# Sums of the layer input h for the gate products: h stored whole and its quarters loaded, instead of added up from two halves

## The chip, the cores and the metric

One core of one Trainium2 chip runs the whole program in one launch. The metric is device time in microseconds; 910.93 us before, the median of 3 runs. The core has five engines that run their own instruction streams and wait for each other on semaphores: PE (TensorE, matrix products), ACT (ScalarE), DVE (VectorE), POOL (GpSimd) and SP (SyncE). In this program SP only issues transfers, POOL issues some from software as well, and 16 DMA engines carry them.

## The reference, cut to what matters

A decoder layer on 512 tokens of 1024 features. One normalised input `h` feeds three causal mixers, and a sigmoid gate per branch and channel merges them.

```python
h = rmsnorm(x, norm_mix_pre[layer])
(a_q, ..., c_q, c_k, c_v, mg) = jnp.split(h @ w_in[layer], split_points, axis=-1)
o_a = nsa_mixer(a_q, ...)
o_b = gla_mixer(b_q, ...)
o_c = moba_mixer(c_q, c_k, c_v, rel_c)
g = jax.nn.sigmoid(mg).reshape(b, s, N_BRANCHES, D_MODEL)
merged = (g[:, :, 0] * (o_a @ w_branch_a[layer])
          + g[:, :, 1] * (o_b @ w_branch_b[layer])
          + g[:, :, 2] * (o_c @ w_branch_c[layer]))
x = x + rmsnorm(merged @ w_out[layer], norm_mix_post[layer])
```

A SwiGLU FFN of the same kind follows. The change lies in how `mg`, the 3072 gate logits of `h @ w_in`, is made, and beside the heads of `nsa_mixer` and `moba_mixer`.

## The kernel before

**Products.** Everything is float32. An operand is split into a high part in a shorter format (`fp32r`) and a low part, the rest; a product is three matmuls, low by high, high by low, high by high (`three`, lines 2550 to 2552). The high part is a copy on ACT (`hi`, line 1450, for weights; `w_hi` <- `w_raw`), the low part a subtraction on DVE (`lo`, line 1860; `w_lo` <- `w_raw`, `w_hi`) or, early, on POOL.

**h.** The input is loaded feature-major into `xT` (8 blocks of 128 features by 512 tokens). DVE's `normal(k)` (line 1849) makes each block the normalised h, counted by `hn_ready`; ACT copies the high part into `hh`, and DVE subtracts the low part into `hl`, counted by `h_lo`. After that h exists as `hh` and `hl`, and the place of `xT` is written again: by DVE's `kd` (line 2071) and by POOL's memset of `state`, both of the GLA stage, and later by others.

**Stages.** From 0 to about 227 us the kernel projects h with `w_in`, one weight chunk after another (chunk c lies in raw slot c % 4, its split parts in slot c % 2; `fetch(c)` on SP loads it). From about 227 to 462 us it runs the heads, and from there the branch and output projections and the FFN. The change lies in the second stage, but for one store and two waits near 45 to 65 us.

**Units.** The heads are cut into 96 units of some 2.4 us (one branch, one head, one tile of 128 queries), written out by `attention_pe`, `attention_act`, `attention_dve`, and loops of SP and POOL over the same u. At step u:
- PE makes the scores of unit u (two matmuls, lines 1048 and 1049), transposes the probabilities of unit u-6 (line 1057; it waits for POOL's `s_prob` and for `t_lo` of unit u-7, which is DVE's `pTl`), multiplies unit u-8 with its values (lines 1074, 1076) and then does the share of the gate logits that belongs to u.
- DVE adds bias and takes minima of the scores (`sc` <- `bank`, `fullb`, line 904), subtracts `pTl` (line 931), runs `h_sums(u)`, and last the low part of a weight whose high part ACT made one unit earlier.
- ACT takes the exponential (line 738), copies `pTh`, copies a finished gate tile out, makes the high part of an h sum where one is due, and last the high part of a weight (`HIGH_AT`: at u = 5, 9, 13, 17 and so on while plain tiles last).
- POOL scales the probabilities (line 1328) and issues the last two of 16 transfers that prepare weight sums in HBM (`gate_sums(1, 6)` at u = 2, an HBM copy, and `gate_sums(1, 7)` at u = 6, an HBM copy that adds).
- SP issues what the unit needs, strictly in order: the bias band of the head after next, fetches of weight chunks, stores of gate tiles.

**Gate logits.** Units 0 to 31 do 8 plain tiles of 128 channels by 512 tokens, four units each, out of `hh` and `hl`. Tile f lies in PSUM; ACT copies it to `gl_out` at u = 4f+5 (lines 766, 767) and SP stores it from there at u = 4f+6 (line 1236). There is one `gl_out`, so the copy of tile f waits for the store of tile f-1. Tile 7 is copied at u = 32 (`U_PAIRED`, lines 706 to 709). From unit 32 on, 16 more tiles are made as 8 pairs, with seven products of half size each for a pair (Strassen's scheme, `GATE_OPS`). Their right operands are quarters of h (features 0-511 or 512-1023 by tokens 0-255 or 256-511) and four sums of quarters: s1, s2 and s4, which have places of their own (`hs`), and s3, which is made in `h21` and replaces the quarter that nothing reads any more (`hh` and `hl` [0:4, tokens 256-511]). A pair's outputs are gathered in `gl_left(q)` and `gl_right(q)`; for odd q these are `gl_out` and the right half of a raw slot.

**Making the sums.** `h_sums(u)` on DVE first adds high and low of four quarters, and then combines them: 

```
u = 7, 8, 12, 19   h_whole: a quarter = hh + hl
u = 11             s1 = quarter(0-511, late) - quarter(512-1023, late)
u = 15             s2 = s1 - quarter(0-511, early)
u = 16             s3 = quarter(0-511, early) - quarter(0-511, late), into h21
u = 20             s4 = quarter(512-1023, early) + s2
u = 23, 24, 27     low parts of s1, s2, s4;   u = 35: low part of s3
```

ACT makes the high parts of s1, s2, s4 at u = 13, 18, 22 (line 772) and that of s3 at u = 33 (line 775). The places of the sums are those of the MoBA keys and values, which SP has stored to HBM just before (lines 1194 and 1198, counted by `xT_in[2]`).

Of the kernel before, what the change touches and what calls it, by code (L numbers as in the profile page):

```python
# [226 lines left out]
def program(nc, wpack, small_d, rows_d, mask_d, x_d, xt_d, pre_d, out_d):  # L227
    ctx = ExitStack()
    with ctx:
# [97 lines left out]
        h_full = at(16, "h_full", [P, KD, SEQ])  # L327
# [373 lines left out]
        def attention_act(sa, hi):  # L701

            sa.wait_ge(near_out, 32)
            for u in range(STEPS):
                q, r = divmod(u - U_PAIRED, UNITS_PER_PAIR)
                if u == U_PAIRED:
                    sa.wait_ge(w_used, C_PAIRED)
                    sa.wait_ge(gl_stored[0], 16 * 4)
                    sa.activation(gl_out[:, :], gate_bank(G_PLAIN - 1)[:, :], ACT.Copy).then_inc(gl_copied, 1)
                if r == 1 and 0 <= q < G_PAIRS:  # L710
                    if q == 0:
                        sa.wait_ge(part_sum, 3)
                    elif q == 1:
                        sa.wait_ge(gl_stored[1], 16 * 4)
# [6 lines left out]
                elif r == 3 and 0 <= q < G_PAIRS:  # L721
                    if q == 0:
                        sa.wait_ge(pv_done, head_units(1)[1] + 1)
                    elif q == 1:
                        lo_split(sa, C_PAIRED - 1)
                    else:
                        sa.wait_ge(gl_stored[1], 16 * (3 + q))
# [40 lines left out]
                if u in (13, 18, 22):  # L768
                    n = (13, 18, 22).index(u)
                    name = ("s1", "s2", "s4")[n]  # L770
                    sa.wait_ge(part_sum, (1, 2, 4)[n])
                    sa.activation(hs_hi[name][:, :, :], hs[name][:, :, :], ACT.Copy).then_inc(tx_hi, 1)
                elif u == U_PAIRED + 1:
                    sa.wait_ge(w_used, C_PAIRED)
                    sa.activation(hh[:, 0:4, 256:512], h21[:, :, :], ACT.Copy).then_inc(tx_hi, 1)
# [58 lines left out]
        def attention_dve(ve, link, lo, stacked_low):  # L834
            early, late = slice(0, 256), slice(256, 512)

            def h_whole(to, rows, tokens):
                link(ve.tensor_tensor(to[:, :, :], hh[:, rows, tokens].bitcast(F32), hl[:, rows, tokens].bitcast(F32),
                                      ALU.add))

# [5 lines left out]
            def h_sums(u):  # L846

                first, second = slice(0, 4), slice(4, 8)
                if u == 7:
                    ve.wait_ge(xT_in[2], 64)  # L850
                    h_whole(h21, first, late)
                elif u == 8:
                    h_whole(h_other, second, late)
                elif u == 11:
                    ve.tensor_tensor(hs["s1"][:, :, :], h21[:, :, :], h_other[:, :, :], ALU.subtract).then_inc(part_sum, 1)
                elif u == 12:
                    ve.wait_ge(part_sum, 1)
                    h_whole(h_other, first, early)
                elif u == 15:
                    ve.tensor_tensor(hs["s2"][:, :, :], hs["s1"][:, :, :], h_other[:, :, :], ALU.subtract).then_inc(part_sum, 1)  # L860
                elif u == 16:
                    ve.tensor_tensor(h21[:, :, :], h_other[:, :, :], h21[:, :, :], ALU.subtract).then_inc(part_sum, 1)
# [2225 lines left out]
```

## Time and profile before

| | before |
|---|---|
| median of 3 runs | 910.93 us (910.92 to 911.74) |
| profiled execution, its own time | 911.08 us |
| span of the profiled execution | 909.3 us |
| mean granted TensorE clock | 0.998 |
| PE busy | 898.3 us, 99% of the span |
| DVE busy | 686.8 us, 76% |
| ACT busy | 513.9 us, 57% |
| POOL busy | 206.8 us, 23% |
| moved by DMA | 171 MB, 188 GB/s over the span |

The profile is of one execution. Its span runs from the first to the last instruction; the execution's own time is 1.8 us longer, for what lies before and behind. Matmuls are pipelined and their drawn ends are modelled: the drawn intervals of neighbours overlap, so "99% busy" does not say that PE never stands, and the time between two starts says more than the drawn duration. An entry such as `[0.38 <-DVE pTl L931]` behind an instruction is idle time of its engine before it, and the instruction that ended the wait.

### The profile page before, as it was taken

What the parts mean: (1) busy time and instruction counts of PE and PEld (TensorE: products, weight loads), DVE (VectorE), ACT (ScalarE), POOL (GpSimd) and SP (SyncE); (2) the same over time, 40 slices, a digit from 0 to 9 for tenths busy, and PEclk for the clock granted to TensorE, in tenths of its full rate; (3) what the DMA queues carried; (4) which work ended last, traced back from release to release, by engine and by line L of the source; (5) the groups of instructions that cost most, each with busy time, mean ns of one, the idle gap of its engine ahead of it and who ended that gap; (6) DMA issues with size and microseconds to landing.
All of it is one profiled execution on the core that took longest, in us unless ns stands there. A gap on an engine that the chain in (4) does not pass through costs nothing.

```text
span 909.3 us, 15326 instructions
## 1 busy us (share of the span) xinstructions
PE 898.3 (99%) x5524; PEld 803.6 (88%) x5524; DVE 686.8 (76%) x1249; ACT 513.9 (57%) x988; POOL 206.8 (23%) x208
## 2 busy tenths in 40 slices
PE   9999999999999999999999999999999999999997
PEld 8888888888888899999988888989999999988886
DVE  5998656372588688889857748868888888779776
ACT  6743345343556777878854436345555655556562
POOL 3010264444235444545520001111000100000000
PEclk9999999999999999999999999999999999999999
DMA  9456668755761255569837943476877862334562
GB/s 349 160 146 165 220 197 275 225 165 159 270 193 53 87 172 167 167 201 312 277 111 255 323 150 117 151 166 216 216 227 196 215 185 100 109 159 163 207 204 98
DMA packets 57654, 171.14 MB, mean 188 GB/s; under 512 B 6068, under 2 KB 8692, under 8 KB 56828
## 3 DMA queue, kind: packets, MB, share of 16 engines
q1 hardware_dynamic: 47404, 130.84, 41.9%
q0 software_dynamic: 9344, 35.65, 16.5%
q10 hardware_dynamic: 832, 3.67, 1.3%
q8 instruction: 45, 0.74, 0.3%
q14 instruction: 29, 0.24, 0.1%
HBM read 154.19 MB, written 53.51 MB: 228 GB/s over the span
## 4 chain that ended last, share of the span: by engine, by line
PE 85%; DVE 6%; ACT 4%; DMA 3%; issue 2%; SPq 0%; DVEq 0%; ACTq 0%
PE bank L2550 25%; PE bank L2552 24%; PE bank L2551 24%; PE bank L1057 2%; PE bank L2615 1%; DMA gate_logits<-gl_out 1%; DVE w_lo L1860 1%; ACT w_hi L1450 1%; PE bank L2569 1%; PE bank L1049 1%; PE bank L1076 1%; PE bank L1074 1%; PE bank L1048 1%; DVE sc L904 1%; DVE pTl L931 1%
## 5 line engine op out<-in xcount | busy, mean ns | idle before, releaser
L1450 ACT ACTIVATE w_hi<-w_raw 128x1024 fp32r<-128x1024 f32 (+2 forms) x124 | 106.2, 858 | 125.1 <-PE bank L2552 121.1
L1860 DVE TENSOR_TENSOR w_lo<-w_raw,w_hi 128x512 fp32r<-128x512 f32 (+2 forms) x103 | 112.5, 1093 | 37.9 <-ACT w_hi L1450 37.5
L2550 PE MATMUL bank<-h_hi,w_lo 128*128 128x512 f32 (+1 forms) x352 | 126.3, 359 | 0.0
L2552 PE MATMUL bank<-h_hi,w_hi 128*128 128x512 f32 (+1 forms) x352 | 123.6, 351 | 0.0
L2551 PE MATMUL bank<-h_lo,w_hi 128*128 128x512 f32 (+1 forms) x352 | 123.5, 351 | 0.0
L1328 POOL TENSOR_TENSOR sc<-sc,ast 128x512 f32<-128x512 f32 (+1 forms) x96 | 86.3, 927 | 112.1 <-DVE ast L926 85.5
L2552 PE MATMUL bank<-tx_hi,op_hi 128*128 128x256 f32 x288 | 81.5, 283 | 0.0
L2551 PE MATMUL bank<-tx_lo,op_hi 128*128 128x256 f32 x288 | 81.5, 283 | 0.0
L2550 PE MATMUL bank<-tx_hi,op_lo 128*128 128x256 f32 x288 | 81.5, 283 | 0.0
L738 ACT ACTIVATE sc<-sc,ast 128x512 f32<-128x512 f32 (+1 forms) x96 | 53.8, 561 | 48.5 <-DVE ast L904 48.1
L2552 PEld LDWEIGHTS bank<-h_hi,w_hi 128*128 128x128 f32 x352 | 66.4, 189 | 9.1
L2550 PEld LDWEIGHTS bank<-h_hi,w_lo 128*128 128x128 f32 x352 | 66.4, 189 | 8.4 <-issue 0.4
L2551 PEld LDWEIGHTS bank<-h_lo,w_hi 128*128 128x128 f32 x352 | 66.5, 189 | 7.9
L1321 POOL TENSOR_TENSOR w_lo<-w_raw,w_hi 128x1024 fp32r<-128x1024 f32 x22 | 52.8, 2398 | 90.8 <-ACT w_hi L1450 90.8
L2305 DVE TENSOR_TENSOR op_lo<-op_sum,op_hi 128x512 fp32r<-128x512 f32 x72 | 49.6, 688 | 20.8 <-ACT op_hi L1688 20.2
L904 DVE CUSTOM_DVE_ANT_0 sc<-bank,fullb 128x512 f32<-128x512 f32 (+1 forms) x96 | 46.4, 483 | 24.0 <-PE bank L1049 22.1
L2551 PE MATMUL bank<-h_lo,op_hi 128*128 128x256 f32 x216 | 61.1, 283 | 0.0
L2552 PE MATMUL bank<-h_hi,op_hi 128*128 128x256 f32 x216 | 61.1, 283 | 0.0
L2550 PE MATMUL bank<-h_hi,op_lo 128*128 128x256 f32 x216 | 61.1, 283 | 0.0
L1695 ACT ACTIVATE part<-bank 128x256 f32<-128x256 f32 x72 | 27.5, 382 | 58.2 <-PE bank L2552 58.1
L2550 PEld LDWEIGHTS bank<-tx_hi,op_lo 128*128 128x128 f32 x288 | 55.3, 192 | 0.0
L2551 PEld LDWEIGHTS bank<-tx_lo,op_hi 128*128 128x128 f32 x288 | 55.3, 192 | 0.0
(413 smaller groups left out, 2593.6 us busy)
## 6 DMA issues: line engine op xcount, KB each, us to landing
w_raw<-wpack SPq DMA_DIRECT2D x110, 512.0 KB, 4.7
down_sums<-wpack POOLq DMA_DIRECT2D x18, 768.0 KB, 6.8
gate_sums<-wpack POOLq DMA_DIRECT2D x12, 1024.0 KB, 8.8
dn_right<-down_sums SPq DMA_DIRECT2D x12, 768.0 KB, 4.2
w_raw<-gate_sums SPq DMA_DIRECT2D x32, 256.0 KB, 2.8
dn_right<-wpack SPq DMA_DIRECT2D x9, 768.0 KB, 4.4
w_raw<-wpack SPq DMA_DIRECT2D x24, 256.0 KB, 2.9
gl_in<-gate_logits SPq DMA_DIRECT2D x24, 256.0 KB, 5.1
```

Of the source, the lines that this page charges most:

```text
L738: sa.activation(probs(u), probs(u), ACT.Exp, bias=stat_of(u, 0), scale=-1.0, accum_out=stat_of(u, 1)).then_inc(s_exp, 1)
L904: ve.tensor_tensor_reduce(probs(u), score_bank(u)[:, 0:n], fullb[:, k % 2, 512 - n:512], -1.0, 3e38, ALU.add, ALU.min, stat_of(u, 0)).then ...
L1057: last = te.transpose(bank[2 + v % 2][:, P * (i - j):P * (i - j) + P], sc[:, H % 3, P_AT[i] + P * j:P_AT[i] + P * j + P], ident[:, :])
L1321: pool.tensor_tensor(wl[:, b, 0:n], raw[:, s, 0:n], wh[:, b, 0:n].bitcast(F32), ALU.subtract).then_inc(w_lo_pool, 1)
L1328: pool.tensor_tensor(probs(u), probs(u), stat_of(u, 2).broadcast_to([P, n]), ALU.mult).then_inc(s_prob, 1)
L1450: sa.activation(split_weights(c)[0][:, 0:n], raw[:, s, 0:n], ACT.Copy).then_inc(w_hi, 1)
L1695: sa.activation(part[:, p % 2, i, :], seven_bank(p, (0, 1, 0, 0)[i]), ACT.Copy).then_inc(part_out, 1)
L1860: ve.tensor_tensor(low[:, 0:n], raw[:, c % RAW_SLOTS, 0:n], high[:, 0:n].bitcast(F32), ALU.subtract).then_inc(w_lo_dve, 1)
L2305: ve.tensor_tensor(opl[o % RING][:, :], source, oph[o % RING][:, :].bitcast(F32), ALU.subtract).then_inc(op_lo, 1)
L2550: mm(out, ll, rh, start=start, stop=False, skip_group_check=True)
L2551: mm(out, lh, rl, start=False, stop=False, skip_group_check=True)
L2552: return mm(out, lh, rh, start=False, stop=stop, skip_group_check=True)
```

## The change

It replaces the four additions of `hh` and `hl` by transfers. SP stores h whole to HBM from `xT` (2 MB) behind `fetch(11)`, once all eight `normal` have run; DVE's `kd` and POOL's memset, which write over that place, wait for the store. At u = 6 SP waits until the MoBA keys are stored and loads the four quarters (512 KB each, 1 KB per run) to the places where the sums will be. DVE combines them at u = 15, 16, 19 and 20; nothing is left at 7, 8, 11, 12. (The sums are the same; an operand of two of them is now read from the place that the result takes.) ACT makes the high parts of s1, s2, s4 at u = 17, 21, 22 instead of 13, 18, 22. The high part of s3 moves from ACT at u = 33 to DVE at u = 32. The last plain tile is copied at u = 32 into `gl_right(1)`, the right half of a raw slot, instead of `gl_out`, and so waits for that slot's last low part instead of the store of tile 6; the waits of the pair q = 1, which uses the same two places next, change with it. The tensor name `h_full` goes.

```diff
@@ -324,7 +324,7 @@
         cvr = at(196, "cv_ring", [P, 2, NT, P], F32R)
         ck_dram = nc.dram_tensor("moba_keys", (8, P, SEQ), F32, kind="Internal").ap()
         cv_dram = nc.dram_tensor("moba_values", (8, P, SEQ), F32, kind="Internal").ap()
-        h_full = at(16, "h_full", [P, KD, SEQ])
+        h_dram = nc.dram_tensor("h_features", (P, KD, SEQ), F32, kind="Internal").ap()
         hs = {name: at(168 + 4 * n, f"h_{name}", [P, 4, 256]) for n, name in enumerate(("s1", "s2", "s4"))}
         hs_low = {name: at(168 + 4 * n, f"h_{name}_low", [P, 4, 256], F32R) for n, name in enumerate(("s1", "s2", "s4"))}
         hs_hi = {name: at(180 + 4 * n, f"h_{name}_hi", [P, 4, 256], F32R) for n, name in enumerate(("s1", "s2", "s4"))}
@@ -705,13 +705,13 @@
                 q, r = divmod(u - U_PAIRED, UNITS_PER_PAIR)
                 if u == U_PAIRED:
                     sa.wait_ge(w_used, C_PAIRED)
-                    sa.wait_ge(gl_stored[0], 16 * 4)
-                    sa.activation(gl_out[:, :], gate_bank(G_PLAIN - 1)[:, :], ACT.Copy).then_inc(gl_copied, 1)
+                    lo_split(sa, C_PAIRED - 1)
+                    sa.activation(gl_right(1), gate_bank(G_PLAIN - 1)[:, :], ACT.Copy).then_inc(gl_copied, 1)
                 if r == 1 and 0 <= q < G_PAIRS:
                     if q == 0:
                         sa.wait_ge(part_sum, 3)
                     elif q == 1:
-                        sa.wait_ge(gl_stored[1], 16 * 4)
+                        sa.wait_ge(gl_stored[0], 16 * 4)
                     elif q == 2:
                         sa.wait_ge(pv_done, head_units(3)[1] + 1)
                     else:
@@ -722,7 +722,7 @@
                     if q == 0:
                         sa.wait_ge(pv_done, head_units(1)[1] + 1)
                     elif q == 1:
-                        lo_split(sa, C_PAIRED - 1)
+                        sa.wait_ge(gl_stored[1], 16 * 4)
                     else:
                         sa.wait_ge(gl_stored[1], 16 * (3 + q))
                     gate_product(sa, len(GATE_OPS) * q + 1)
@@ -765,14 +765,11 @@
                     if f >= 1:
                         sa.wait_ge(gl_stored[(f - 1) % 2], 16 * ((f - 1) // 2 + 1))
                     sa.activation(gl_out[:, :], gate_bank(f)[:, :], ACT.Copy).then_inc(gl_copied, 1)
-                if u in (13, 18, 22):
-                    n = (13, 18, 22).index(u)
+                if u in (17, 21, 22):
+                    n = (17, 21, 22).index(u)
                     name = ("s1", "s2", "s4")[n]
-                    sa.wait_ge(part_sum, (1, 2, 4)[n])
+                    sa.wait_ge(part_sum, (1, 3, 4)[n])
                     sa.activation(hs_hi[name][:, :, :], hs[name][:, :, :], ACT.Copy).then_inc(tx_hi, 1)
-                elif u == U_PAIRED + 1:
-                    sa.wait_ge(w_used, C_PAIRED)
-                    sa.activation(hh[:, 0:4, 256:512], h21[:, :, :], ACT.Copy).then_inc(tx_hi, 1)
                 for c in HIGH_AT.get(u, ()):
                     hi(c)
 
@@ -832,12 +829,6 @@
                                  ALU.subtract).then_inc(cs_lo, 1)
 
         def attention_dve(ve, link, lo, stacked_low):
-            early, late = slice(0, 256), slice(256, 512)
-
-            def h_whole(to, rows, tokens):
-                link(ve.tensor_tensor(to[:, :, :], hh[:, rows, tokens].bitcast(F32), hl[:, rows, tokens].bitcast(F32),
-                                      ALU.add))
-
             def h_low(n, name):
                 ve.wait_ge(tx_hi, n + 1)
                 ve.tensor_tensor(hs_low[name][:, :, :], hs[name][:, :, :], hs_hi[name][:, :, :].bitcast(F32),
@@ -845,32 +836,28 @@
 
             def h_sums(u):
 
-                first, second = slice(0, 4), slice(4, 8)
-                if u == 7:
-                    ve.wait_ge(xT_in[2], 64)
-                    h_whole(h21, first, late)
-                elif u == 8:
-                    h_whole(h_other, second, late)
-                elif u == 11:
+                if u == 15:
+                    ve.wait_ge(xT_in[4], 96)
                     ve.tensor_tensor(hs["s1"][:, :, :], h21[:, :, :], h_other[:, :, :], ALU.subtract).then_inc(part_sum, 1)
-                elif u == 12:
+                elif u == 16:
                     ve.wait_ge(part_sum, 1)
-                    h_whole(h_other, first, early)
-                elif u == 15:
-                    ve.tensor_tensor(hs["s2"][:, :, :], hs["s1"][:, :, :], h_other[:, :, :], ALU.subtract).then_inc(part_sum, 1)
-                elif u == 16:
-                    ve.tensor_tensor(h21[:, :, :], h_other[:, :, :], h21[:, :, :], ALU.subtract).then_inc(part_sum, 1)
+                    ve.tensor_tensor(h21[:, :, :], hs["s2"][:, :, :], h21[:, :, :], ALU.subtract).then_inc(part_sum, 1)
                 elif u == 19:
-                    h_whole(hs["s4"], second, early)
+                    ve.wait_ge(part_sum, 2)
+                    ve.tensor_tensor(hs["s2"][:, :, :], hs["s1"][:, :, :], hs["s2"][:, :, :], ALU.subtract).then_inc(part_sum, 1)
                 elif u == 20:
                     ve.wait_ge(part_sum, 3)
                     ve.tensor_tensor(hs["s4"][:, :, :], hs["s4"][:, :, :], hs["s2"][:, :, :], ALU.add).then_inc(part_sum, 1)
                 elif u in (23, 24, 27):
                     n = (23, 24, 27).index(u)
                     h_low(n, ("s1", "s2", "s4")[n])
+                elif u == U_PAIRED:
+                    ve.wait_ge(part_sum, 4)
+                    ve.wait_ge(w_used, C_PAIRED)
+                    ve.tensor_copy(hh[:, 0:4, 256:512], h21[:, :, :]).then_inc(tx_hi, 1)
                 elif u == U_PAIRED + 3:
                     ve.wait_ge(tx_hi, 4)
-                    ve.tensor_tensor(hl[:, first, late], h21[:, :, :], hh[:, first, late].bitcast(F32),
+                    ve.tensor_tensor(hl[:, 0:4, 256:512], h21[:, :, :], hh[:, 0:4, 256:512].bitcast(F32),
                                      ALU.subtract).then_inc(tx_lo, 1)
 
             ve.wait_ge(ob_out, 32)
@@ -1167,6 +1154,9 @@
             sp.dma_start(small[:, :], small_d[:, :]).then_inc(small_in, 16)
             for c in range(N_FIRST, C_GATE + RAW_SLOTS):
                 fetch(c)
+                if c == 11:
+                    sp.wait_ge(hn_ready, KD)
+                    sp.dma_start(h_dram, xT[:, :, :]).then_inc(xT_in[3], 16)
                 if c == 14:
                     sp.wait_ge(dist_ready, 18)
                     sp.dma_start(dist_dram[:, :], dist[64:72, :]).then_inc(dist_out, 16)
@@ -1206,6 +1196,10 @@
                 if u == head_units(5)[1] + PV_LAG + 2:
                     sp.wait_ge(pv_done, head_units(5)[1] + 1)
                     moba_keys(9, own=False)
+                if u == 6:
+                    sp.wait_ge(xT_in[2], 64)
+                    for to, rows, tokens in ((h21, 0, 256), (h_other, 4, 256), (hs["s2"], 0, 0), (hs["s4"], 4, 0)):
+                        sp.dma_start(to[:, :, :], h_dram[:, rows:rows + 4, tokens:tokens + 256]).then_inc(xT_in[4], 16)
                 if u == U_PAIRED + 12:
                     sp.wait_ge(xT_in[2], 64)
                     sp.wait_ge(part_sum, 4)
@@ -1233,7 +1227,7 @@
                 f = u // 4 - 1
                 if u % 4 == 2 and 0 <= f < G_PLAIN:
                     sp.wait_ge(gl_copied, f + 1)
-                    sp.dma_start(gate_dram[f, :, :], gl_out[:, :]).then_inc(gl_stored[f % 2], 16)
+                    sp.dma_start(gate_dram[f, :, :], gl_right(1) if f == G_PLAIN - 1 else gl_out[:, :]).then_inc(gl_stored[f % 2], 16)
                 if u == N_NSA + PV_LAG + 4:
                     sp.wait_ge(s_full, N_NSA)
                     sp.wait_ge(pv_done, N_NSA)
@@ -1372,6 +1366,7 @@
                     gate_sums(*EARLY_SUMS[c])
                 if c == 6:
                     pool.wait_ge(h_lo, KD)
+                    pool.wait_ge(xT_in[3], 48)
                     pool.memset(state[:, :, :, :], 0.0).then_inc(const_ready, 1)
                 k = c - C_O
                 if 0 <= k < NT:
@@ -2068,6 +2063,7 @@
                     gla_mul(c - 6)
                 if c == 7:
                     b3 = bT[:, :].rearrange("p (n c) -> p n c", c=P)
+                    ve.wait_ge(xT_in[3], 48)
                     ve.tensor_tensor(kd[:, :].rearrange("p (n c) -> p n c", c=P),
                                      b3[:, :, P - 1:P].broadcast_to([P, 8, P]), b3, ALU.subtract).then_inc(kd_sub, 1)
                 if c == 9:
```

## Rows read from the trace of the kernel before

**Rows 1.** The page's first part: busy time, share of the span, instructions.

```profile
PE 898.3 (99%) x5524; PEld 803.6 (88%) x5524; DVE 686.8 (76%) x1249; ACT 513.9 (57%) x988; POOL 206.8 (23%) x208
```

**Rows 2.** What PE waited for: us in all, times, longest.

```profile
PE bank L1057 <- DVE pTl L931: 1.8, 7, 0.4
...
PE bank L2550 <- ACT gl_even L729: 1.1, 1, 1.1
```

**Rows 3.** PE in order of time: start, us, instruction, [idle before, releaser].

```profile
255.24 0.28 PE L1048 MATMUL bank<-ak,aqs 128*128 128x256 f32 x1
255.35 0.28 PE L1049 MATMUL bank<-ak,aqs 128*128 128x256 f32 x1
...
256.01 0.30 PE L1057 MATMUL bank<-ident,sc 128*128 128x128 f32 x1 [0.38 <-DVE pTl L931]
...
275.39 0.30 PE L1057 MATMUL bank<-ident,sc 128*128 128x128 f32 x1 [0.32 <-DVE pTl L931]
...
285.27 0.30 PE L1057 MATMUL bank<-ident,sc 128*128 128x128 f32 x1 [0.40 <-DVE pTl L931]
...
318.04 0.35 PE L2550 MATMUL bank<-h_s_hi,w_lo 128*128 128x256 f32 x1 [1.05 <-ACT gl_even L729]
```

**Rows 4.** ACT, DVE and PE in order of time, units 9 to 12.

```profile
256.52 0.59 ACT L767 ACTIVATE gl_out<-bank 128x512 f32<-128x512 f32 x1
257.00 1.05 ACT L1450 ACTIVATE w_hi<-w_raw 128x1024 fp32r<-128x1024 f32 x1
258.09 1.23 DVE L1860 TENSOR_TENSOR w_lo<-w_raw,w_hi 128x1024 fp32r<-128x1024 f32 x1 [0.74 <-ACT w_hi L1450]
259.44 0.29 DVE L931 TENSOR_TENSOR pTl<-bank,pTh 128x128 fp32r<-128x128 f32 x1
260.59 0.49 PE L1057 MATMUL bank<-ident,sc 128*128 128x128 f32 x3
```

**Rows 5.** Tile views at 240.0 and 247.6, the critical chain, POOL's timeline.

```profile
L1198 SPq DMA_DIRECT2D moba_keys<-cks x1: 370/370/370, 240.0 to 240.0; - x1
...
DMA to landing us min/median/max: 8.2/8.2/8.2
...
L1236 SPq DMA_DIRECT2D gate_logits<-gl_out x1: 326/326/326, 247.6 to 247.6; - x1
...
DMA to landing us min/median/max: 4.9/4.9/4.9
...
257.14 7.79 DMA gate_logits<-gl_out
...
256.00 0.88 POOL L1343 DMA_DIRECT2D gate_sums<-wpack  x1
```

**Rows 6.** Windows: us, busy PE, PEld, DVE, ACT, POOL, PEclk, DMA share, GB/s.

```profile
247.00:254.00 7.00, 7.00 (x42) 6.04 (x41) 5.77 (x14) 4.16 (x11) 2.74 (x5) 1.00 1.02 408
80.50:81.00 0.50, 0.50 (x4) 0.42 (x3) 0.47 (x2) 0.00 (x0) 0.00 (x0) 1.00 1.07 343
```

**Rows 7.** DVE and ACT in order of time, units 17 to 21.

```profile
278.12 1.23 DVE L1860 TENSOR_TENSOR w_lo<-w_raw,w_hi 128x1024 fp32r<-128x1024 f32 x1 [1.25 <-ACT w_hi L1450]
...
278.63 1.06 ACT L772 ACTIVATE h_s_hi<-h_s 128x1024 fp32r<-128x1024 f32 x1
...
287.35 1.23 DVE L1860 TENSOR_TENSOR w_lo<-w_raw,w_hi 128x1024 fp32r<-128x1024 f32 x1 [0.74 <-ACT w_hi L1450]
```

**Rows 8.** ACT at unit 32; DVE at units 32 and 0 us.

```profile
310.05 0.60 ACT L709 ACTIVATE gl_out<-bank 128x512 f32<-128x512 f32 x1 [2.37 <-DMA gate_logits<-gl_out]
...
311.70 0.56 DVE L904 CUSTOM_DVE_ANT_0 sc<-bank,fullb 128x384 f32<-128x384 f32 x1 [0.81 <-PE bank L1049]
...
4.44 0.47 DVE L1865 CAST w_hi<-w_raw 128x592 fp32r<-128x592 f32 x1 [3.37 <-DMA w_raw<-wpack]
```

**Rows 9.** DVE in order of time, around 44 and 60 us.

```profile
43.80 0.74 DVE L1849 SCALAR_TENSOR_TENSOR xT<-xT,pre,rrow 128x512 f32<-128x512 f32 x1
...
59.53 1.23 DVE L2071 TENSOR_TENSOR kd<-bT 128x1024 f32<-128x1024 f32 x1
```

## The prediction

> **What bounds the kernel now.** I read the profile's first part, then what TensorE (PE) waited for, then PE, ScalarE (ACT) and VectorE (DVE) in order of time through units 5 to 36, then the DMA of that stretch. PE is busy in 99% of the span [rows 1], so an edit pays only where PE visibly stands. PE's longest waits behind the start are seven on DVE's `pTl`, 1.8 us together, and one of 1.1 on ACT's `gl_even` [rows 2]. A matmul is drawn until its modelled end, while its successor starts earlier: 0.11 us later in [rows 3] where 0.28 is drawn. So a stall is the bracketed wait plus about 0.17. That gives 0.55 at unit 10 (256.01), 0.49 at unit 18 (275.39), 0.57 at unit 22 (285.27) and 1.2 at unit 35 (318.04) [rows 3]. Everything this change can win in the attention stage is about 3 us.
>
> **What it removes.** The four whole-h additions are gone and the differences sit at units 15, 16, 19 and 20. Units 7, 8, 11 and 12 lose a DVE operation each: the 0.55 of unit 10 goes. Units 15 to 20 keep as many as they had. ACT no longer makes s1's high part at unit 13 (1.06 us, the duration of its sister at 278.63 [rows 7]). There it stood ahead of the weight split on which DVE waits, so DVE's backlog into units 15 to 18 shrinks by 1.06 and the 0.49 of unit 18 goes.
>
> **What it moves to units 17 and 21.** The same 1.06 us now stands ahead of the split of unit 17, and s2's ahead of that of unit 21. DVE already stands idle for those splits, 1.25 us and 0.74 [rows 7], so it is late by the whole 1.06. Behind the first follow the DVE operations of units 19 and 20 and a PE stall that exists already (unit 22): +1.06, bounds 0.5 and 1.1. Behind the second PE barely waits today; the case that resembles it most is unit 13 before, which ended in 0.49: I take +0.6, bounds 0 and 1.06. s4's high part stays at unit 22.
>
> **Unit 32.** Before, ACT stands 2.37 us until the store of the seventh plain tile has landed and `gl_out` is free [rows 8]; then its queue runs late until PE stands 1.2 us. In the raw slot's half nothing is in flight, since the slot's last full-width tile was split long before. Third sum's high part leaves ACT too (1.05 us as a copy of that shape, by the sister in [rows 7]). On DVE, where it now stands at the end of unit 32, there is a hole of 0.81 us [rows 8]. Its price there isn't shown: a 128x592 copy from and to SBUF with the same types took 0.47 [rows 8], by width 0.81; the 1024-wide subtraction took 1.23 [rows 7]. I take 0.8, as a copy is the nearer row: it fits the hole, and the 1.2 goes. With 1.23 the two splits behind it and PE's unit 34 come 0.4 late, and 0.8 is won.
>
> **Storing h.** SP issues it behind the ninth new fetch, once the last `normal` has run (43.80 and one more of 0.74 behind it [rows 9]), at about 45.3. A 2 MB store of a like tile landed 8.2 us after issue [rows 5]: 53.5. The DVE write that now waits for it runs at 59.53 [rows 9], so it has 6 us to spare; the next fetch behind it on SP waits for a slot anyway. POOL's wait ends at h's low part, about as late. Nothing.
>
> **Loading the quarters.** This is the expensive part, and its cost isn't on DVE. At unit 6 SP waits until the keys are stored: issued at 240.0, landed 8.2 later, 248.2 [rows 5]. It then issues four loads at about 0.4 each and only then the store of the first plain tile, at 249.9 instead of 247.6 [rows 5]. Same queue, so 4 x 0.52 = 2.10 MB go ahead of it. The engines are full there: share 1.02, 408 GB/s over 247 to 254 [rows 6]. At that rate 2.10 MB are 5.1 us; in 512-byte pieces a full half microsecond moved 343 GB/s [rows 6], 6.1 us; 1 KB runs lie between, 5.6. The store landed at 247.6 + 4.9 = 252.5 [rows 5]. Now: 257.6 at least (252.5 + 5.1), and if all that filled the engines until 254 comes first, 254 + 5.6 = 259.6. POOL's adding DMA is issued at 256.0 [rows 5] and reaches the engines while the store's last packets are queued; for that I add 0.7: 260.3.
> The Trainium skill ("DMA: Bandwidth & Descriptors", Specifications) puts a core's limit to HBM at about 358 GB/s, by which 2.10 MB would be 5.9 us and the landing an estimated 0.3 later. The 408 of [rows 6] is above that limit; I keep the rows.
>
> Who waits? At unit 9 ACT copies the second plain tile into the same `gl_out`, and must wait for that store. Queued behind this wait on ACT are the split of unit 9, `exp` of unit 10 and `pTh`; DVE waits for the split, and its `pTl` lets PE transpose in unit 12. Before, the copy began at 256.52 and that `pTl` ended at 259.44 + 0.29 = 259.73, 3.21 later; PE wanted it at 260.59 [rows 4]. PE now arrives 0.55 earlier, at 260.04, so the copy may start no later than 256.83. Started at 260.3, PE stands 3.5 us. The second tile's store, behind it, is issued later too; its reader comes at unit 13, by when PE itself is 3 us later: nothing, or a second stall in the bad case below.
>
> **The sum**, against the profiled execution's 911.08: -0.55 - 0.49 + 1.06 + 0.6 - 1.2 + 3.5 = +2.9, 914.0. That execution stands 0.15 above the median 910.93: 913.8.
>
> **Rivals.** *The store meets the adding DMA.* The second tile's store, issued 1.1 us after that DMA, needed 7.79 us for 256 KB and landed at 264.9 [rows 5]. If the first tile's store has packets left when the adding DMA gets going, it shares that fate: landing 264.9, a stall of 8.1, 918.4. For it: 1 KB pieces, a full queue. Against: DMAs from software come onto full engines late. The Trainium skill (same page, Queues, rings and completion order) has each engine take turns between queues packet by packet; by that rule each small packet left would wait for a large adding one, which is this rival. No row here shows the two with a backlog.
>
> *The queue drains in time.* The landing comes before 256.83, so ACT doesn't wait and the rest nearly cancels: -0.58, 910.4. It needs 2.10 MB in 4.3 us, 488 GB/s, or other transfers that step back; no window shows that rate.
>
> *Faster.* The queue drains in time, and ACT's slack swallows the copies at units 17 and 21, as it swallowed the one at unit 18 before. It decides where DVE's splits (278.12, 287.35 [rows 7]) start no later than now. Then -0.55 - 0.49 - 1.2 = -2.24: 908.7. For it: PE has few waits at all. Against: DVE waits for exactly these splits.
>
> *It doesn't reach what it says:* DVE stands at 59.53 for the store of h, or at unit 15 for the quarters. Both have 6 us or more, so this needs a DMA twice as slow as the row; price some us.
>
> **How the numbers follow.** Forecast 0.46 (911 to 916 with its bounds), the adding DMA 0.16, drained 0.21, faster 0.15, the last 0.02. What this kernel's measurement can tell from no change is 0.2%, 1.8 us: below 909.1 is faster, above 912.7 slower. Faster 0.15; same 0.23 (drained, and the forecast's lowest edge); slower 0.62. The range 909.3 to 918.6 leaves out most of the faster case and what lies beyond the adding DMA's.
>
> **What would show it.** Right: SP's store of the first tile issued near 249.9 and landing after 257; ACT's copy of unit 9 idle "<-DMA gate_logits<-gl_out" for some us; one PE wait of 2 to 5 us at unit 12, on `pTl`; no waits at units 10, 18 and 35; longer ones at units 21 to 26; DVE's copy at unit 32 at 0.7 to 0.9. Wrong: the store landing before 256.8, no wait of ACT at unit 9, a PE wait on the weight splits in units 6 to 12, or any stall near 60 us.

## The result, and the profile after

The changed kernel took 920.12 us (median of 6 runs, 916.73 to 924.84) against 911.59 for the kernel before beside it: a ratio of 1.0095, 95% interval 1.0067 to 1.0123. The forecast was 913.8 and slower, range 909.3 to 918.6: the direction and the place were right, the size was too small by more than half. The profiled execution was the shortest of the six, 916.73 us with a span of 914.9; before it was 911.08 and 909.3.

The first part of the changed kernel's page:

```profile
PE 899.2 (98%) x5524; PEld 804.8 (88%) x5524; DVE 682.2 (75%) x1246; ACT 513.4 (56%) x987; POOL 205.3 (22%) x208
```

The longest entry of what its PE waited for (us in all, times, longest):

```profile
PE bank L1044 <- DVE pTl L918: 7.2, 8, 5.0
```

Against [rows 1] the busy times say nothing: DVE lost 4.6 us of work and the program became longer. Against [rows 2] the longest of the waits on `pTl` has grown from 0.4 us to 5.0, and the wait on `gl_even` is gone. PE in order of time shows where (start, us, instruction, idle before):

```profile
264.94 0.88 PE L1044 MATMUL bank<-ident,sc 128*128 128x128 f32 x3 [4.98 <-DVE pTl L918]
...
266.47 0.63 PE L2547 MATMUL bank<-h_lo,w_hi 128*128 128x512 f32 x1
266.90 0.63 PE L2548 MATMUL bank<-h_hi,w_hi 128*128 128x512 f32 x1
...
268.18 0.41 PE L2548 MATMUL bank<-h_hi,w_hi 128*128 128x512 f32 x1
...
286.01 0.52 PE L1044 MATMUL bank<-ident,sc 128*128 128x128 f32 x3 [0.71 <-DVE pTl L918]
291.26 0.30 PE L1044 MATMUL bank<-ident,sc 128*128 128x128 f32 x1 [0.41 <-DVE pTl L918]
301.44 0.30 PE L1044 MATMUL bank<-ident,sc 128*128 128x128 f32 x1 [0.34 <-DVE pTl L918]
```

264.94 is unit 12. With the 0.17 that a bracket leaves out the stall is 5.15. The stalls of units 10 and 18 of [rows 3] are gone; 286.01 is unit 20 (0.88, new), 291.26 is unit 22 (0.58, the one that stood at 285.27), 301.44 is unit 26 (0.51; 0.12 before). At unit 35, where 1.2 stood at 318.04, nothing is left.

The chain that ended last, through that stretch (start, us, what):

```profile
239.72 8.12 DMA moba_keys<-cks
...
249.39 1.94 SPq L1202
...
251.37 10.13 DMA gate_logits<-gl_out
...
262.08 1.06 ACT w_hi L1445
...
263.16 0.69 DVE w_lo L1855
...
264.59 0.21 DVE pTl L918
```

This is the forecast's chain, link by link: keys stored, four loads issued (the last of them at 249.39), only then the store of the first plain tile, which landed at 251.37 + 10.13 = 261.50; then ACT's weight split of unit 9, DVE's low part, `pTl`, PE. ACT's own row:

```profile
261.58 0.60 ACT L767 ACTIVATE gl_out<-bank 128x512 f32<-128x512 f32 x1 [6.65 <-DMA gate_logits<-gl_out]
```

What the forecast did not have is in the windows across and behind the stall (columns as in [rows 6]; the last but two is the granted clock):

```profile
258.00:261.00 3.00, 1.96 (x9) 1.27 (x7) 0.00 (x0) 0.00 (x0) 0.00 (x0) 1.00 1.10 334
261.00:264.00 3.00, 0.00 (x0) 0.00 (x0) 0.84 (x1) 2.20 (x5) 0.00 (x0) 1.00 1.05 226
264.00:266.00 2.00, 1.06 (x6) 1.09 (x6) 1.97 (x9) 1.33 (x4) 0.23 (x1) 0.70 1.10 266
266.00:268.00 2.00, 2.00 (x6) 1.61 (x6) 0.03 (x1) 0.63 (x3) 2.00 (x3) 0.50 0.70 256
268.00:270.00 2.00, 2.00 (x13) 1.74 (x13) 1.02 (x3) 0.41 (x1) 0.53 (x2) 0.95 0.04 16
```

PE stood still from 259.8 to 264.94. The granted clock was still 1.00 in the window up to 264; when PE went on it was 0.50, the 1.2 GHz level. Until 268.18 a matmul of 512 columns starts 0.43 after its predecessor (266.47 to 266.90) instead of 0.23. The 3.24 us from 264.94 to 268.18 would have been half as long at full clock: 1.6 us more.

DVE's rows for the smaller terms:

```profile
59.32 1.23 DVE L2067 TENSOR_TENSOR kd<-bT 128x1024 f32<-128x1024 f32 x1
...
284.23 1.23 DVE L1855 TENSOR_TENSOR w_lo<-w_raw,w_hi 128x1024 fp32r<-128x1024 f32 x1 [2.20 <-ACT w_hi L1445]
...
317.48 1.42 DVE L857 CAST h_hi<-h 128x1024 fp32r<-128x1024 f32 x1
```

And POOL's beside the last of them:

```profile
317.31 4.59 POOL L1322 TENSOR_TENSOR sc<-sc,ast 128x512 f32<-128x512 f32 x4 [6.15 <-DVE ast L913]
```

`kd` ran without a wait, 0.2 earlier than in [rows 9]. The low part of unit 17 now waited 2.20 for ACT, where [rows 7] have 1.25: the copy ahead of it cost 0.95. The high part of s3 took 1.42 on DVE, not 0.8. All of it ran beside POOL's scaling, in this profile and in every other one that has this copy. A subtraction of 128x1024 on DVE takes 1.22 in units without POOL and 1.95 to 2.02 beside it (units 16, 20 and 24 here), so 1.42 is a price with such a neighbour; what the copy takes alone, no run shows.

### The profile page after: what moved, and what is told of

Same layout as the page of the kernel before. It is cut to its first block, busy times and chain, and to the rows that moved or that the text cites. A ratio compares the mean times of both kernels' runs of the same rounds, so it can differ in the third digit from the quotient of the medians.

```text
span 914.9 us, 15326 instructions
## 1 busy us (share of the span) xinstructions
PE 899.2 (98%) x5524; PEld 804.8 (88%) x5524; DVE 682.2 (75%) x1246; ACT 513.4 (56%) x987; POOL 205.3 (22%) x208
## 4 chain that ended last, share of the span: by engine, by line
PE 85%; DVE 6%; DMA 3%; ACT 3%; issue 2%; SPq 1%; DVEq 0%; ACTq 0%
PE bank L2546 25%; PE bank L2548 24%; PE bank L2547 24%; PE bank L1044 2%; PE bank L2611 1%; DVE w_lo L1855 1%; ACT w_hi L1445 1%; DMA gate_logits<-gl_out 1%; PE bank L1063 1%; PE bank L2565 1%; PE bank L1061 1%; PE bank L1036 1%; DMA moba_keys<-cks 1%; PE bank L1035 1%; DMA w_raw<-gate_sums 1%
```

## The experiments

Three readings stood against each other. Q: the order on SP's queue makes the store late. D: the adding DMA, `gate_sums(1, 7)`, makes it late. O: the excess sits elsewhere, in the new order of ACT and DVE at units 15 to 28. A fourth, C, was that the four loads fill the DMA engines, so that the store would be late on any queue. Each run has its own neighbours of the kernel before, and the ratio is to these.

### The changed kernel once more

No edit.

> The changed kernel unaltered, for a second profile. Theory Q (queue): the store of the first plain tile stands behind the four loads on SP's queue, ACT waits for it at unit 9, PE stands at unit 12 (5.1 us in the first profile, span 914.9), and the runs of 918 to 925 us are those in which that store lands later still: this profile has a stall of 5 to 13 us at unit 12, and span minus stall minus time lost to a lower granted clock right behind it stays within 1 us of the first profile's. Rival O (order): the excess sits in the units 17 to 28, where ACT and DVE do their work in another order: then the stall at unit 12 is again near 5.1 and a slower run shows larger stalls at units 17 to 28.

918.33 us (4 runs, 916.47 to 922.71), ratio 1.0072 (1.0046 to 1.0098). Its profile is of an execution of 919.41, span 917.7. The two waits of PE, from 240 to 460 us, that are clearly longer than in the first profile:

```profile
266.42 0.88 PE L1044 MATMUL bank<-ident,sc 128*128 128x128 f32 x3 [6.40 <-DVE pTl L918]
...
442.57 0.50 PE L1035 MATMUL bank<-ckx,cqs 128*128 128x512 f32 x1 [0.75 <-DMA ck_ring<-moba_keys]
```

The stall of unit 12 grew from 5.15 to 6.57, since the store landed 11.5 us after its issue instead of 10.1. With 0.92 for a wait on the MoBA keys, which the first profile does not have, and 0.2 more at the low clock (PE goes on at 266.42, the clock is back at about 270), that is 2.5 of the 2.8 us between the two spans. So between these two profiles the length follows that store, and there is a second place of chance, which is taken up in the last experiment. The waits of units 20 to 28 are the same to 0.02 us, so O falls as the main cause. None of the longest runs was profiled. Their mean clock says something: over the ten runs of the changed kernel it falls as the time grows, from 0.997 in the three shortest (916.5 to 917.2) to 0.993 in the three longest (921.1 to 924.8). As an estimate, 0.004 of 920 us is 3.7 us of clock, so some 7 us more at the lower level, which is half; part of them passed while PE stood. That points to unit 12, as the wait for the keys came with no drop of the clock in any profile; it does not show it.

### The loads behind the store

```diff
-                if u == 6:
-                    sp.wait_ge(xT_in[2], 64)
-                    for to, rows, tokens in ((h21, 0, 256), (h_other, 4, 256), (hs["s2"], 0, 0), (hs["s4"], 4, 0)):
-                        sp.dma_start(to[:, :, :], h_dram[:, rows:rows + 4, tokens:tokens + 256]).then_inc(xT_in[4], 16)
                 if u == U_PAIRED + 12:
...
                 if u % 4 == 2 and 0 <= f < G_PLAIN:
                     sp.wait_ge(gl_copied, f + 1)
                     sp.dma_start(gate_dram[f, :, :], gl_right(1) if f == G_PLAIN - 1 else gl_out[:, :]).then_inc(gl_stored[f % 2], 16)
+                if u == 6:
+                    sp.wait_ge(xT_in[2], 64)
...
```

> The changed kernel with the four loads issued behind the store of the first plain tile instead of ahead of it. Q: the store lands at 252 to 254, ACT does not wait at unit 9, the stall of unit 12 is gone; the loads now stand ahead of the next fetch and meet the adding DMA, so the second tile's store may land 1 to 3 us later than 264.9 and cost up to 2 us at unit 16: 909.5 to 913 us. Rival C (contention of the 16 engines, whatever the order on the queue): the store still lands after 257 and the time stays above 914. Rival O: above 914 with no wait of ACT at unit 9.

914.06 us (11 runs), ratio 1.0023 (1.0014 to 1.0031): two thirds of the loss gone, and 1.1 us above the range that Q gave. The tile view of the two stores, issued at 247.6 and 255.6 (who waited for them, and issue to landing):

```profile
  ACT gl_out L767: 4.6, 1
...
DMA to landing us min/median/max: 5.3/9.2/13.1
```

PE of that run in order of time:

```profile
272.17 0.88 PE L1044 MATMUL bank<-ident,sc 128*128 128x128 f32 x3 [2.67 <-DVE pTl L918]
```

The first store landed 5.3 us after issue, at 252.9, and unit 12 has no stall. C falls by its own sign, with the reserve that this store was issued before the loads. But the second store, behind the loads and beside the adding DMA, took 13.1 us, to 268.7; now ACT waited 4.6 us at unit 13 and PE 2.84 at unit 16, with the clock at 0.50 from 272 to 274 behind it. The wait had moved on by one tile. By its letter O's sign came true as well (above 914 without a wait of ACT at unit 9), but the loss lies at unit 16 and comes by the second store.

### The adding DMA later

```diff
-GATE_SUMS_AT = {2: (1, 6), 6: (1, 7)}
+GATE_SUMS_AT = {2: (1, 6), 19: (1, 7)}
```

> The changed kernel with the adding DMA, gate_sums(1, 7), issued by POOL at unit 19 instead of unit 6; the loads stay ahead of the store. Q with the loads alone as the cause: the store lands at 257.5 to 259.5, a stall of 1 to 3 us at unit 12, no drop of the granted clock: 911 to 914 us. Rival D (the adding DMA decides): the store lands before 257, no stall at unit 12, 909.5 to 911, and the spread of the runs falls below 1.5 us from the 8 us that the changed kernel showed. If the adding DMA has no part: stall of 5 and 916 to 921 as before.

917.76 us (6 runs, 915.79 to 919.33), ratio 1.0060 (1.0047 to 1.0073). The store landed 9.2 us after its issue at 251.3, at 260.5: 1.0 earlier than in the first profile of the changed kernel and 2.5 earlier than in the second. So between these profiles the adding DMA adds 1 to 2.5 us to the landing, and the loads alone already bring it to 260.5; D as the main cause falls. Q's own numbers were missed too (a landing by 259.5, no drop of the clock, 911 to 914), and the time alone lies where the adding DMA has no part (916 to 921): its part shows in the landing only. The stall was 4.2 us, shorter than either, and yet the windows show the clock low for longer:

```profile
264.00:266.00 2.00, 1.99 (x8) 1.81 (x9) 1.06 (x5) 1.65 (x6) 1.16 (x2) 0.50 0.68 193
266.00:268.00 2.00, 2.00 (x7) 1.61 (x6) 0.00 (x0) 0.00 (x0) 1.59 (x3) 0.50 0.17 70
268.00:271.00 3.00, 3.00 (x14) 2.64 (x14) 1.04 (x3) 1.85 (x5) 0.00 (x0) 0.65 0.00 0
```

4 us at 0.50 and 3 at 0.65 are 2.0 + 1.05, some 3 us lost where the changed kernel lost 1.6. So a landing 1 us earlier hardly shows in the time: what the clock takes back does not grow with the stall.

### The loads on another queue

The loads leave SP's loop and stand in ACT's:

```diff
                 for c in HIGH_AT.get(u, ()):
                     hi(c)
+                if u == 6:
+                    sa.wait_ge(xT_in[2], 64)
+                    for to, rows, tokens in ((h21, 0, 256), (h_other, 4, 256), (hs["s2"], 0, 0), (hs["s4"], 4, 0)):
+                        sa.dma_start(to[:, :, :], h_dram[:, rows:rows + 4, tokens:tokens + 256]).then_inc(xT_in[4], 16)
```

> The changed kernel with the same four loads at the same time, but issued by ACT at unit 6 on its own queue; the store is then alone ahead on SP's. Q (the queue's order is what delays the store): the store lands at 253 to 256, ACT waits little or not at all at unit 9 (it may start until 256.8), and the time falls to 911 to 915, the second store meeting the adding DMA as in the store-first run. C (the engines' contention is what delays it, whatever the queue): the store lands after 258, a stall of 2 us or more at unit 12, 916 to 920.

912.83 us (11 runs), ratio 1.0005 (0.9994 to 1.0016). The same bytes at the same time (the first load is issued at 248.03, in the changed kernel at 247.87) and in the same order among themselves: the stores landed 5.2 and 6.7 us after issue, at 252.7 and 263.4, and ACT did not wait for either. The first store was issued at 247.51, ahead of the loads, and alone would not tell Q from C. The second does: it was issued at 256.65, while the loads were still under way on ACT's queue (they landed from 257.1 to 264) and the adding DMA had just been issued, and it took 6.7 us, less than the 7.79 of [rows 5]. That settles Q against C. What is left has another cause, in ACT's rows in order of time:

```profile
249.14 4.02 ACTq L778 DMA_DIRECT2D h_s<-h_features x2
253.21 0.40 ACT L738 ACTIVATE sc<-sc,ast 128x128 f32<-128x128 f32 x1 [4.12 <-issue]
```

Issuing the last two loads held ACT for 4 us, and PE stood 1.6 us at unit 9: 3.26 of the 4 went to the fourth load, issued with three still under way on the queue.

### Both: loads behind the store, adding DMA at unit 19

The two edits of above together.

> The changed kernel with the loads behind the first plain tile's store and the adding DMA at unit 19. Q and D together: the four loads land by 260, the second store at 260 to 263 instead of 268.7, no PE stall over 0.3 us at units 12 and 16 and no drop of the granted clock; what is left at units 22 to 35 is about 1.9 us where the kernel before has 3.9 from unit 10 to 35: 909.5 to 911.2 us, ratio 0.997 to 0.9995. Rival: the second store stays late although the adding DMA is gone, so the loads alone are too much ahead of it: stall of 1 us or more at unit 16, 912 to 914.

910.64 us (10 runs), ratio 0.9980 (0.9971 to 0.9989): the change is now faster than the kernel before. The stores landed 4.9 and 7.5 us after issue, at 252.8 and 263.4; no stall at units 12 and 16, and the granted clock stayed at 1.00 from 247 to 280. (The last load landed at 261.2, 1.2 later than expected, and the second store 0.4 later.) PE's waits from 240 to 335 us are 1.6 us in brackets, in four pieces; the largest is unit 20's, as in the changed kernel. What PE waited for in that stretch:

```profile
PE bank L1044 <- DVE pTl L918: 1.6, 4, 0.7
```

And DVE in order of time, with the same wait at unit 17:

```profile
278.01 1.23 DVE L1855 TENSOR_TENSOR w_lo<-w_raw,w_hi 128x1024 fp32r<-128x1024 f32 x1 [2.20 <-ACT w_hi L1445]
```

That is the term of units 17 and 21, in the open. What the loads themselves are worth in this version is taken up with the controls below.

### ACT's copies where it has no weight split

```diff
-                if u in (17, 21, 22):
+                if u in (18, 20, 22):
```

> As the one before, and ACT's high parts of s1, s2, s4 at units 18, 20, 22, where ACT has no weight split, instead of 17, 21, 22. The forecast's term for units 17 and 21 (1.06 and 0.6) says that this gives back up to 1.5 us; the profile of the store-first run, where only 0.24 and 0.48 us of stall stand at units 25 and 26, says 0.3 to 0.7: 909.0 to 910.5. Rival (ACT has slack there): no difference to the run before, within 0.3.

909.63 us (5 runs), ratio 0.9969 (0.9956 to 0.9981), 1.0 below the run before it; the intervals overlap, so by time alone this is not shown; the rows show it. DVE at unit 17 in order of time:

```profile
276.19 1.23 DVE L1855 TENSOR_TENSOR w_lo<-w_raw,w_hi 128x1024 fp32r<-128x1024 f32 x1 [1.25 <-ACT w_hi L1445]
```

What PE waited for from 240 to 335 us:

```profile
PE bank L1044 <- DVE pTl L918: 0.6, 2, 0.4
```

DVE waits 1.25 again, as in [rows 7], and the stalls of units 20 and 26 are gone: 1.0 of the 1.6 us in brackets. The forecast's sign for this move was right.

### The work on the sums spread

On top of that, DVE's differences at units 12, 15, 19, 23 and low parts at 24, 27, 31, and ACT's high parts at 14, 20, 24:

```diff
-                if u in (18, 20, 22):
+                if u in (14, 20, 24):
...
-                if u == 15:
+                if u == 12:
...
-                elif u == 16:
+                elif u == 15:
...
-                elif u == 20:
+                elif u == 23:
...
-                elif u in (23, 24, 27):
+                elif u in (24, 27, 31):
```

> As the run with ACT at 18, 20, 22, but the work on the sums spread: differences at units 12, 15, 19, 23, high parts at 14, 20, 24, low parts at 24, 27, 31, so that units 16 and 20, where DVE's subtraction runs beside POOL's scaling and took 2 us, are free. If DVE's backlog is what the stalls of units 22 and 26 show: those fall from 1.05 us together to 0.5 or less, 908.6 to 910.0. Rival: the stalls only move to units 14 and 26, no difference within 0.3, or DVE stands at unit 12 for loads that land after 261 and the time is over 911.

908.51 us (5 runs), ratio 0.9958 (0.9945 to 0.9970), and in a second set 908.65, ratio 0.9957 (0.9943 to 0.9971). What PE waited for from 240 to 335 us is down to one entry:

```profile
PE bank L1044 <- DVE pTl L918: 0.2, 1, 0.2
```

The stall of unit 26 had gone with the run before; here that of unit 22 goes (0.39 in brackets). What changed for DVE is the place of the differences, the last of them in the run before and in this one:

```profile
280.11 2.02 DVE L850 TENSOR_TENSOR h_s<-h_s,h_s 128x1024 f32<-128x1024 f32 x1
...
285.33 1.22 DVE L850 TENSOR_TENSOR h_s<-h_s,h_s 128x1024 f32<-128x1024 f32 x1
```

At units 16 and 20, where POOL scales at the same time, they took 1.95 and 2.02; at 15 and 23, 1.21 and 1.22. (The first one, now at unit 12, takes 1.95 beside POOL there, without a stall behind it.) So the stall of unit 22 is read as DVE's backlog from there. ACT's copies moved in the same edit, and the run does not separate the two. Whole h loaded early enough allows this order, as the differences no longer wait for additions; whether the additions, spread likewise, would gain as much was not tried.

The second set, expected:

> The run with the work spread once more, for more executions and as the neighbour of the one above: 907.9 to 909.5 us, ratio 0.994 to 0.9975.

### Unit 32 alone, and two controls

The kernel before with only the edits of unit 32, as in the diff of the change at `U_PAIRED`, `gl_right(1)` and the pair q = 1:

> The kernel before with only the edits of unit 32: the last plain tile copied into the raw slot's half, third sum's high part on DVE. Forecast's term: PE's stall of 1.2 us at unit 35 goes and the copy on DVE takes 0.7 to 0.9 us within a hole: 1.0 to 1.4 us faster (ratio 0.9985 to 0.9989). Rival: the copy takes 1.2 us as the subtraction of that shape does and half of the gain goes to unit 34: 0.4 to 0.8 faster.

911.10 us (12 runs), ratio 0.9989 (0.9981 to 0.9998): 0.8 us under its neighbours. PE's wait on `gl_even` is gone as forecast. The copy on DVE took 1.42 us here too, and part of it reached PE: from one and the same matmul near 240 us to one near 333 PE takes 92.89 us in the kernel before and 92.02 here, 0.9 less and not 1.2, and the missing 0.3 lies in small delays between 314 and 316, up to unit 34. So the gain is that of the rival, 0.4 to 0.8, rather than the forecast's 1.0 to 1.4.

The kernel before with only the adding DMA at unit 19, and with that and unit 32; the diffs are those of above:

> Control: the kernel before with only the adding DMA moved from unit 6 to unit 19. There no load of h is ahead of the plain tiles' stores and ACT does not wait at units 9 and 13, so by Q nothing changes: within 0.5 us of the kernel before. Rival: moving that DMA is itself the gain of the 910.6 run, then 1 to 2 us faster.

> Control: the kernel before with the edits of unit 32 and the adding DMA at unit 19, but with h's quarters still added up on DVE. If loading the quarters is worth what the forecast gave it (0.55 at unit 10 and 0.49 at unit 18, less what units 17 and 21 give back), this run stays at the 0.8 us that the edits of unit 32 gave (ratio 0.9985 to 0.9995), some 0.5 to 1 us above the run with the loads behind the store (0.998). Rival: loading is worth nothing even there, and this run too comes to 0.998 or less.

912.01 us, ratio 1.0003 (0.9994 to 1.0012), and 911.31 us, ratio 0.9991 (0.9982 to 1.0000). Moving that DMA is worth nothing by itself; it matters only where loads stand ahead of a store. With h still added up the gain stops at that of unit 32, while the run with the loads behind the store came to 0.9980. The two intervals overlap, and the rows do not give that difference to the loads. The stretch of PE's starts from 240 to 333 us, one profile each:

| version | us |
|---|---|
| the kernel before | 92.89 |
| only the adding DMA at unit 19 | 92.66 |
| unit 32 and the adding DMA, h added up | 91.96 |
| loads behind the store, adding DMA at 19 | 92.17 |
| and ACT's copies at 18, 20, 22 | 90.58 |
| and the work spread (two profiles) | 89.82, 89.81 |

The first two rows differ by 0.2 where nothing should. In the simple version loading the quarters is worth nothing in this stretch: units 17 and 21 take back what units 10 and 18 give. Only with ACT's copies moved is it 1.4 under the additions, and with the work spread 2.1.

### The other place of chance

```diff
-                elif u == N_NSA + PV_LAG + 8:
+                elif u == N_NSA + PV_LAG + 19:
```

The second 1 MB load of the GLA output, from unit 80 to 91, on the version with the work spread.

> As the run with the work on the sums spread, and the second 1 MB load of the GLA output, which stands ahead of the MoBA keys of unit 88 on SP's queue, issued at unit 91 instead of 80. In most profiles of this study, the controls without loads of h among them, PE stands 0.3 to 1.4 us there for ck_ring. If that load's place causes it, the wait goes and the time falls by 0.5 to 1.2 us below the run beside it. Rival: the keys are late for another reason (their own wait for the head before), then within 0.3 us of it.

907.22 us (5 runs, 907.05 to 908.15), ratio 0.9944 (0.9930 to 0.9958), against 908.65 of its neighbour: 1.4 less, a little more than expected. The intervals overlap, though four of the five runs lie below the shortest of the neighbour's. What PE of the neighbour waited for from 400 to 460 us, and this run's does not:

```profile
PE bank L1035 <- DMA ck_ring<-moba_keys: 0.8, 1, 0.8
```

The load of the keys that PE waited for landed 7.3 us after its issue in the neighbour and 3.6 in this run. The wait stood in most profiles of this study with 0.3 to 1.4 us, in the first control too, where nothing of h is loaded: again a small load that PE needs behind a large one that nobody needs yet, on the same queue. It is absent from some profiles with the old place as well (the first of the changed kernel and the store-first run), so its absence from one profile alone would not show the cause; the landing and the five runs make it likely. This is the fastest version: 5.3 us under the kernel before, and its runs lie within 1.1 us.

## Why the prediction was wrong in size

- **Which path sets the end**: right. First tile's store behind the loads, ACT at unit 9, DVE's `pTl`, PE at unit 12; the profile has this chain, and putting the loads behind the store or on another queue took the stall of unit 12 away.
- **The landing, 260.3**: measured 261.5 and 263.0, 1.2 and 2.7 later, and this is the term that was mis-sized. The forecast had the store itself land at 259.6 before the adding DMA's 0.7. In the two profiles the last load ahead of it landed only at 259.5 and 260.2, and the store 2.0 and 2.8 behind it; without the adding DMA the last load landed at 259.9 and the store 0.6 behind, at 260.5. So the loads were 0.9 short and the adding DMA, for which 0.7 stood, added 1.0 to 2.5. The rate of [rows 6], 408 GB/s, did not carry over: from 258 to 261 the engines moved 334 GB/s at a busy share of 1.10, and in the 4 us before some 356. The store was also issued at 251.37 and not at 249.9, because the fourth load's issue took 1.94 us instead of 0.4; whether that cost anything isn't shown, as the loads ahead of it were under way for 8 us more.
- **The rival with the adding DMA**: as a single cause wrong, but its mixture with the forecast is what happened: the store met it with packets left. By the Trainium skill ("DMA: Bandwidth & Descriptors", Queues, rings and completion order) an engine takes turns between queues packet by packet. The trace agrees in sign: 9.2 us from issue to landing without that DMA, 10.1 and 11.5 with it. In the first profile it was issued at 254.45, and its first packets came at 259.0, about when the loads ahead of the store ended. The full fate of [rows 5], 264.9, was not reached.
- **The stall of 3.5**: 5.15 and 6.57. Of the excess 1.2 and 2.7 are the later landing; in the first profile the other 0.4 are PE itself, which was ready at 259.8 and not at 260.04, and 0.14 between the end of `pTl` and PE's start.
- **No term for the clock**: this is the step that failed outright, a cost put at nothing without a reason. A forecast that has PE standing for 3.5 us has to ask at what clock it goes on. Here it went on at 1.2 GHz and lost 1.6 us, 1.8 in the second profile and 3 with the adding DMA at unit 19. The Trainium skill ("TensorE: Matmul & The Clock Gate", Part 1) says that an idle array falls back to that level; the windows agree, and the price is the rows'.
- **Units 10 and 18**: the first gone, the second down to 0.1, as forecast.
- **Units 17 and 21**: +1.06 and +0.6 forecast; units 20 and 26 show 0.88 and 0.4 more than before, and moving ACT's copies off units 17 and 21 gave 1.0 us in the median, 1.6 in PE's stretch from 240 to 333 us. The sign was right, the first size a little high, and the first stall came at unit 20, not 22.
- **Unit 32**: the 1.2 at unit 35 went as forecast, but the copy's price, 0.8 with 1.23 as the other bound, was 1.42 and outside the bounds, beside POOL's scaling, of which the forecast did not think. 0.3 of it reached PE by unit 34: 0.9 net in the profile of the edit alone, 0.8 in its median, which is what the forecast gave for 1.23.
- **Storing h, the waits of `kd` and at unit 15**: nothing, as forecast; the 2 MB store landed 6.8 us after issue, before `kd` by some 7 us.

The profiled execution adds up: -0.55 - 0.4 (unit 18) + 0.88 + 0.4 - 1.2 + 5.15 + 1.6 = +5.9, where PE's stretch from 240 to 333 us grew by 6.0 and the span by 5.6. The median is another 3 us above that execution; the second profile shows what such runs are made of (a later landing, the wait for the keys), and the mean clocks say that the longest spent more time at the lower level. What carries the median from 916.7 to 920.1 is so known in part only.

## What to carry to other kernels

A load that nobody needs for 20 us can still cost much by its place in a queue. Before moving work from an engine to a DMA queue, list what is issued behind it on that queue, who waits for that, and by when it must land; issue the urgent small store first, and keep large transfers of other queues out of that stretch. A predicted stall of PE is not the whole price: add what the granted clock does behind it. And when the path is clear again, look at the order once more: the same change, with the loads behind the store, the adding DMA out of the way and the work spread over other units, went from 6 to 9 us slower to 4 us faster; 5 with the load of the GLA output moved too.

## What was not expected of the hardware

- Issuing is not always 0.4 us. The fourth 512 KB load behind three others took 1.94 us to issue on SP and held it; the store behind it took 1.94 again, and the fetch after that 0.40. On ACT the same two last loads took 4.02, and ACT's next activation started 4.12 late.
- The clock behind a stall: low until 268.2 after a stall of 5.15 us, but low until about 270 after one of 4.2, and low as well after the 2.84 of the store-first run. In these profiles the length of the stall does not give the price.
- DVE beside POOL: a subtraction of 128x1024 on DVE took 1.21 to 1.23 us without POOL and 1.95 to 2.02 while POOL scaled the probabilities, before and after the change. The float32 to `fp32r` copy of that shape took 1.42, always beside POOL; the 128x592 copy of [rows 8] had taken 0.47.
